# Rotary scores of four decoded sequences on four strips of 32 partitions, scores issued in groups of four

### Which function is being tuned?

```python
def block(args):
    qn, qp, qpos = args
    s = (jnp.einsum('bqhd,bkhd->bhqk', qn, k_nope)
         + jnp.einsum('bqhd,bkd->bhqk', qp, k_pe)).astype(jnp.float32) * scale
    s = jnp.where(kc[None, :] <= (qpos // CHUNK)[:, None], s, NEG)
    p = jax.nn.softmax(s, axis=-1)
    return jnp.einsum('bhqk,bkhd->bqhd', p.astype(v.dtype), v)
```

### What was edited?

The rotary queries and keys of sequences b = 0 to 3 (and 4 to 7) lie on partitions 32 (b mod 4) to 32 (b mod 4) + 31, in one block for each group of four. A new function `rope_scores` issues the four rotary products of a group one after another, each over its 32 partitions and into its own bank; they start the accumulation, and the latent products add to it. The waits for the keys of a group stand in `rope_scores`. Sequences 0 to 3 are scored as before in order, 4 to 6 together at job 3, 7 at job 4. The clears of q_pe and of the upper partitions of cb_p are gone. The loads of sequences 4 to 7 are issued as all keys, then all values; those of 0 to 3 stay in order. VectorE copies new columns of four sequences ahead of the jobs instead of three.

```diff
-                for b in range(DEC_BATCH):
-                    s = b % 4
+                def cached_keys(b):
                     if b >= 4:
                         sp.wait_ge(s_scored, l * JOBS + (J_SB + b - 3))
-                    sp.dma_start(cb_p[0:ROPE, s, 0:PAST], io["cb_p"][l * DEC_BATCH + b]).then_inc(bcache_loaded[s], 16)
+                    sp.dma_start(cb_p[rope_rows(b), b // 4, 0:PAST], io["cb_p"][l * DEC_BATCH + b]).then_inc(bcache_loaded[b % 4], 16)
...
+                for b in range(4):
+                    cached_keys(b)
+                    cached_values(b)
...
+                for b in range(4, DEC_BATCH):
+                    cached_keys(b)
+                for b in range(4, DEC_BATCH):
+                    cached_values(b)
...
-                    pe.wait_ge(bcache_loaded[cs], l * (32 * DEC_BATCH // 4) + 32 * (b // 4 + 1))
-                    pe.wait_ge(s_newcols, l * DEC_BATCH + (b + 1))
-                    out = score_bank(j)[:, 0:KEYS_B]
                     for a in range(KC):
-                        pe.matmul(out, q_lat[:, a, b, :, :], cb_t[:, cs, a, :], start=a == 0, stop=False,
-                                  skip_group_check=True)
-                    last = pe.matmul(out, q_pe[:, b, :, :], cb_p[:, cs, :], start=False, stop=True, skip_group_check=True)
+                        last = pe.matmul(score_bank(j)[:, 0:KEYS_B], q_lat[:, a, b, :, :], cb_t[:, b % 4, a, :], start=False,
+                                         stop=a == KC - 1, skip_group_check=True)
                 last.then_inc(s_scored, 1)
+
+            def rope_scores(l, g):
+
+                for cs in range(4):
+                    pe.wait_ge(bcache_loaded[cs], l * (32 * DEC_BATCH // 4) + 32 * (g + 1))
+                pe.wait_ge(s_newcols, l * DEC_BATCH + 4 * (g + 1))
+                if g > 0:
+                    pe.wait_ge(s_exped, l * JOBS + (J_SB + 4 * g))
+                for b in range(4 * g, 4 * g + 4):
+                    pe.matmul(score_bank(J_SB + b)[:, 0:KEYS_B], q_pe[rope_rows(b), g, :, :], cb_p[rope_rows(b), g, :],
+                              start=True, stop=False, skip_group_check=True)
...
+            def sample_jobs(l):
+
+                rope_scores(l, 0)
+                for j in range(J_SB, J_SB + 3):
+                    score_b(l, j)
+                gate_blocks(l, GATE_SB, range(6, KD))
+                turn_b(l, J_SB)
+                for j in range(J_SB, JOBS):
+                    if j == J_SB:
+                        score_b(l, j + 3)
+                    elif j == J_SB + 3:
+                        rope_scores(l, 1)
+                        for e in range(J_SB + 4, J_SB + 7):
+                            score_b(l, e)
+                    elif j == J_SB + 4:
+                        score_b(l, j + 3)
+                    g, k, n = gate_part(j)
+                    gate_blocks(l, g, range(k, k + n))
+                    pv_b(l, j)
+                    if j + 1 < JOBS:
+                        turn_b(l, j + 1)
```

More of the change, by code:

```diff
@@ L351, in build @@
         cb_v = at("cb_v", [P, 4, KC, KV_LORA], F32, D0)
-        cb_p = at("cb_p", [P, 4, KEYS_B], F32, rstd_off)
+        cb_p = at("cb_p", [P, DEC_BATCH // 4, KEYS_B], F32, rstd_off)
         E0 = D0 + N_QT * SEQ * 4
@@ L369, in build @@
         assert I0 + 2 * KC * KEYS_B * 4 + 4096 <= I0 + 4 * KC * KEYS_B * 4
-        q_pe = at("q_pe", [P, DEC_BATCH, H_B, DEC_SEQ], F32, sum_off)
+        q_pe = at("q_pe", [P, DEC_BATCH // 4, H_B, DEC_SEQ], F32, sum_off)
         new_rows = at("new_rows", [P, P + KV_LORA], F32, sum_off)
@@ L528, in halves, with rope_rows @@
             return four[:, :, :].rearrange("p (a b) t -> p b a t", b=2)[:, n]
+        def rope_rows(b):
+            return slice(b % 4 * ROPE, (b % 4 + 1) * ROPE)
         def two(ap):
@@ L658, in _, with cached_values @@
                         store_gate(n - 3 - UNIT_GB + GATES_A)
-                for b in range(DEC_BATCH):
-                    s = b % 4
+                def cached_keys(b):
                     if b >= 4:
                         sp.wait_ge(s_scored, l * JOBS + (J_SB + b - 3))
-                    sp.dma_start(cb_t[:, s, :, 0:PAST], io["cb_t"][l * DEC_BATCH + b]).then_inc(bcache_loaded[s], 16)
-                    sp.dma_start(cb_p[0:ROPE, s, 0:PAST], io["cb_p"][l * DEC_BATCH + b]).then_inc(bcache_loaded[s], 16)
+                    sp.dma_start(cb_t[:, b % 4, :, 0:PAST], io["cb_t"][l * DEC_BATCH + b]).then_inc(bcache_loaded[b % 4], 16)
+                    sp.dma_start(cb_p[rope_rows(b), b // 4, 0:PAST], io["cb_p"][l * DEC_BATCH + b]).then_inc(bcache_loaded[b % 4], 16)
+                def cached_values(b):
                     if b == 0 or b >= 4:
                         sp.wait_ge(s_pv, l * JOBS + (J_SB + b - 3 if b else J_SB))
[L669 to L674, removed]
+                    sp.dma_start(cb_v[:, b % 4, :, :], io["cb_v"][l * DEC_BATCH + b]).then_inc(bvalues_loaded[b % 4], 16)
+                for b in range(4):
+                    cached_keys(b)
+                    cached_values(b)
+                sp.wait_ge(s_cvn_zero, l + 1)
+                sp.dma_start(cvn[0:DEC_SEQ, :, :], io["new_rows"][l][:, P:P + KV_LORA].rearrange("(b i) n -> i b n", i=DEC_SEQ)
+                             ).then_inc(b_rows_in, 16)
+                load(l * UNITS + (UNIT_MERGE - 1), 1)
+                for b in range(4, DEC_BATCH):
+                    cached_keys(b)
+                for b in range(4, DEC_BATCH):
+                    cached_values(b)
                 store_gate(GATES - 3)
@@ L1429, in score_b @@
                     pe.wait_ge(s_spread, l * H_B + (j - J_B + 1))
-                if j - 4 >= (J_SB if j >= J_SB else J_B):
+                if J_B <= j - 4 and j < J_SB:
                     pe.wait_ge(s_exped, l * JOBS + (j - 3))
@@ L1438, in score_b @@
                     b = j - J_SB
-                    cs = b % 4
-                    pe.wait_ge(bcache_loaded[cs], l * (32 * DEC_BATCH // 4) + 32 * (b // 4 + 1))
-                    pe.wait_ge(s_newcols, l * DEC_BATCH + (b + 1))
-                    out = score_bank(j)[:, 0:KEYS_B]
                     for a in range(KC):
-                        pe.matmul(out, q_lat[:, a, b, :, :], cb_t[:, cs, a, :], start=a == 0, stop=False,
-                                  skip_group_check=True)
-                    last = pe.matmul(out, q_pe[:, b, :, :], cb_p[:, cs, :], start=False, stop=True, skip_group_check=True)
+                        last = pe.matmul(score_bank(j)[:, 0:KEYS_B], q_lat[:, a, b, :, :], cb_t[:, b % 4, a, :], start=False,
+                                         stop=a == KC - 1, skip_group_check=True)
                 last.then_inc(s_scored, 1)
+            def rope_scores(l, g):
[7 more added lines that the diff above has]
+                              start=True, stop=False, skip_group_check=True)
             def turn_b(l, j):
@@ L1918, in _ @@
                 pe.wait_ge(s_sprep_c, l * 4 + 4)
-                jobs(l, J_SB, JOBS, score_b, turn_b, pv_b, 3, GATE_SB, range(6, KD))
+                sample_jobs(l)
                 gate_blocks(l, GATES - 1, range(0, 2))
@@ L2126, in lat_max @@
             def lat_max(l, a):
-                if J_SB <= a < JOBS - 3:
-                    new_columns(l, a + 3 - J_SB)
+                if J_SB <= a < JOBS - 4:
+                    new_columns(l, a + 4 - J_SB)
                 dve.wait_ge(s_scored, l * JOBS + (a + 1))
@@ L2150, in new_columns @@
                 then(chain, dve.tensor_copy(cb_t[:, s, :, PAST:KEYS_B], ckvT[:, :, t0:t0 + DEC_SEQ]))
-                then(newc, dve.tensor_copy(cb_p[0:ROPE, s, PAST:KEYS_B], kpeT[NOPE:QK_B, t0:t0 + DEC_SEQ]))
+                then(newc, dve.tensor_copy(cb_p[rope_rows(b), b // 4, PAST:KEYS_B], kpeT[NOPE:QK_B, t0:t0 + DEC_SEQ]))
             def gate_out(l, g):
@@ L2181, in jobs @@
                         gate_out(l, lead)
-                    if first == J_B and j == first + 1:
+                    if first == J_B and j == first + 1 or first == J_SB and j == first + 3:
                         lat_max(l, j + 1)
-                    if j + 2 < last and (first == J_SB or j > first):
+                    if j + 2 < last and j != (first + 2 if first == J_SB else first):
                         lat_max(l, j + 2)
@@ L2522, in _ @@
                 jobs(l, J_B, J_SB, GATE_B)
[L2524 to L2528, removed]
+                for b in range(4):
+                    then(qpe if b == 3 else chain, dve.tensor_copy(
+                        q_pe[rope_rows(b), :, :, :].rearrange("p g h q -> p h g q"),
+                        qB[r, :, SEQ:T].rearrange("p h (g b q) -> p h g b q", b=4, q=DEC_SEQ)[:, :, :, b]))
                 dve.wait_ge(s_pv, l * JOBS + J_SB)
-                for b in range(3):
+                for b in range(4):
                     new_columns(l, b)
```

### What does the profiler show before the change?

One profiled execution on the slowest core, in us unless ns is written; L12 is line 12 of the kernel. 1 busy time (PEld: TensorE's weight loads), 2 busy tenths in 40 slices (PEclk: granted clock), 3 DMA queues, 4 the chain that ended last, 5 costly groups with the idle time before them and its releaser, 6 DMA issues.

```text
span 1755.2 us, 31426 instructions
## 1 busy us (share of the span) xinstructions
PE 1737.0 (99%) x12102; PEld 1685.7 (96%) x12102; DVE 1024.5 (58%) x1530; ACT 703.7 (40%) x1384; POOL 632.3 (36%) x513
## 2 busy tenths in 40 slices
PE   9999999999999999999999999999999999999997
PEld 8999988999999999999999999789999999999997
DVE  5664455564874564747546535637658564747464
ACT  5154555313433333424431644542244333424344
POOL 2323311344044444544333232114420444544433
PEclk9999999999999999999999999999999999999999
DMA  5233514442223132231222344144322232221312
GB/s 169 94 129 125 153 60 146 135 143 72 72 75 105 55 104 70 85 97 52 82 85 72 105 133 123 54 150 169 102 72 72 85 102 71 81 97 55 102 55 91
DMA packets 65759, 171.04 MB, mean 97 GB/s; under 512 B 8296, under 2 KB 16904, under 8 KB 65608
## 3 DMA queue, kind: packets, MB, share of 16 engines
q1 hardware_dynamic: 64488, 167.47, 29.6%
q10 hardware_dynamic: 1152, 1.97, 0.3%
HBM read 151.42 MB, written 19.82 MB: 98 GB/s over the span
## 4 chain that ended last, share of the span: by engine, by line
PE 91%; DVE 5%; issue 2%; ACT 1%; DMA 0%; POOL 0%; DVEq 0%; SPq 0%; POOLq 0%; ACTq 0%
PE acc L1708 36%; PE acc L1508 13%; PE acc L1785 12%; PE psU L1785 9%; PE acc L1740 4%; PE psS L1785 3%; PE acc L1630 2%; PE acc L1657 1%; PE psU L1456 1%; PE psU L1471 1%; PE psS L1435 1%; PE acc L1435 1%; PE psU L1488 1%; PE acc L1894 1%; PE psS L1371 0%
## 5 line engine op out<-in xcount | busy, mean ns | idle before, releaser
L747 POOL TENSOR_TENSOR w_lo<-w_raw,w_hi 128x512 fp32r<-128x512 f32 x204 | 276.9, 1379 | 601.4 <-ACT w_hi L813 601.4
L813 ACT ACTIVATE w_hi<-w_raw 128x1024 fp32r<-128x1024 f32 (+2 forms) x194 | 174.1, 898 | 415.8 <-PE acc L1708 377.1
L757 POOL TENSOR_TENSOR w_lo<-w_raw,w_hi 128x256 fp32r<-128x256 f32 (+1 forms) x156 | 128.1, 843 | 239.6 <-ACT w_hi L813 239.6
L776 POOL TENSOR_TENSOR s_raw<-w_raw 128x512 f32<-128x512 f32 x72 | 107.8, 1497 | 243.2 <-DVE s_lo L2198 108.6
L2563 DVE TENSOR_TENSOR xT<-acc,xT 128x640 f32<-128x640 f32 x88 | 72.6, 825 | 199.5 <-PE acc L1708 165.1
L835 ACT ACTIVATE s_hi<-s_raw 128x512 fp32r<-128x512 f32 x142 | 89.0, 627 | 136.9 <-POOL s_raw L776 54.1
L1508 PE MATMUL acc<-h_hi,w_hi 128*128 128x320 f32 x512 | 134.8, 344 | 0.0
L2198 DVE TENSOR_TENSOR a_lo<-w_raw,a_hi 128x512 fp32r<-128x512 f32 x108 | 120.7, 1119 | 21.9 <-ACT a_hi L835 21.5
L2198 DVE TENSOR_TENSOR s_lo<-s_raw,s_hi 128x512 fp32r<-128x512 f32 x142 | 109.1, 785 | 38.4 <-ACT s_hi L835 38.2
L1708 PE MATMUL acc<-h_hi,w_hi 128*128 128x320 f32 x512 | 118.3, 312 | 0.9 <-DVE cq_raw L2447 0.9
L1708 PE MATMUL acc<-act_hi,w_hi 128*128 128x320 f32 x518 | 118.3, 309 | 0.0
(11 more groups left out here) (359 smaller groups left out, 4763.1 us busy)
## 6 DMA issues: line engine op xcount, KB each, us to landing
w_raw<-in_w SPq DMA_DIRECT2D x115, 512.0 KB, 3.5
w_raw<-in_w_pairs SPq DMA_DIRECT2D x72, 512.0 KB, 3.5
w_raw<-in_w SPq DMA_DIRECT2D x50, 256.0 KB, 2.6
gates<-gate SPq DMA_DIRECT2D x32, 320.0 KB, 2.2
tmp<-gates SPq DMA_DIRECT2D x32, 320.0 KB, 3.3
w_raw<-in_w SPq DMA_DIRECT2D x32, 320.0 KB, 2.8
cb_t<-in_cb_t SPq DMA_DIRECT2D x16, 256.0 KB, 3.1
cb_v<-in_cb_v SPq DMA_DIRECT2D x16, 256.0 KB, 2.9
```

Source lines behind the costliest of these rows:

```text
L747: ins = pool.tensor_tensor(w_lo[:, s, a:b], w_raw[:, s, a:b], w_hi[:, s, a:b], ALU.subtract)
L757: ins = pool.tensor_tensor(w_lo[:, n % 2, a:b], w_raw[:, n % 2, a:b], w_hi[:, n % 2, a:b], ALU.subtract)
L776: pool.tensor_tensor(part_raw[o][:, :], x, y, op).then_inc(s_sum, 1)
L813: act.activation(w_hi[:, slot, 0:cols], w_raw[:, slot, 0:cols], ACT.Copy).then_inc(s_w_hi, 1)
```

### What were the times without the change?

| | us |
|---|---|
| median of 3 runs | 1757.44 |
| lowest to highest | 1757.29 to 1758.84 |
| profiled execution, its own time | 1757.01 |
| profiled execution, span of its instructions | 1755.2 |
| PE busy | 1737.0 (99%) |
| DVE busy | 1024.5 (58%) |
| ACT busy | 703.7 (40%) |
| POOL busy | 632.3 (36%) |
| PE share of the chain that ended last | 91% |

### What happened to the run time?

Slower: a run takes 0.55% more time than it did.

| | before, us | after, us |
|---|---|---|
| median of 6 runs each | 1757.53 | 1767.53 |
| lowest to highest | 1756.59 to 1758.84 | 1765.72 to 1768.98 |
| profiled execution, its own time | 1757.01 | 1768.98 |
| profiled execution, span | 1755.2 | 1767.2 |

The changed kernel is slower: the ratio is 1.0055, with a 95% interval of 1.0045 to 1.0066. That is 10.0 us by the medians. Of this, 1.2 us pass before the part that the change touches: over the first 25 us the granted clock is 0.93 in the one and 1.00 in the other.

What follows compares the result with a forecast made beforehand. TensorE, busy for 99% of the span, was taken to bound the kernel; -5.4 (strips) + 9.3 (stand) - 0.6 (old waits) = +3.3 us gave 1760.7, and 1.8 for the clock made 1762.5 us, range 1758.0 to 1766.5.

Steps and rivals of the forecast that it cites:

- The stand: TensorE at the first group's wait for sequence 3's keys: idle for 4.3 and 5.0 us, 9.3 us in all.
- The clock: TensorE after its idle time: granted clock may fall to 0.50, some microseconds of half speed per layer; 1.8 us allowed.
- The strips: Decoded sequences' rotary products: four on separate 32-partition strips overlap, 0.5 us per group of four, 5.4 us saved.
- What went away: Decoded sequences' old scores: their waits for the first four sequences' key loads go, 0.6 us taken off.
- way to not slower: Second layer's loads land a microsecond earlier, its 1.5 us wait for exponentials goes, the clock holds: 1758.2 us.
- the groups' schedule or the new order of the later loads: Experiments' rival: scores 4 to 6 together and reordered loads cost the time; 1760 us or more with own waits.

### Why was the prediction right in direction and short in size?

**Main cause.** The change makes the first score of each layer wait for the keys of four sequences instead of one. The fourth sequence's keys are issued behind three loads of values, and TensorE stands for 4.2 and 4.9 us until they land. The granted clock then falls to 0.50, and the products behind the stand run at half speed, which costs 5.7 us more. With the keys issued ahead of the values alone the loss went: 1756.95 us instead of 1767.53. It also went, 1757.92 us, when each of the first four sequences waited for its own keys alone. With useless products put in the way of the stand, which kept the clock at 1.00, the kernel took 1762.74 us.

**The stand: right.** The prediction read from the trace of before that the fourth sequence's keys land at 285.0 and 1151.3 us, some 9.3 us in all after TensorE comes to them, and that no product lies in front of the wait to fill it. The start of the scores that it counted from in the first layer is this line of the chain before:

```profile
280.74 0.92 PE psS L1444 x4
```

The list of waits after shows 9.1 us.

**The clock: the step that failed.** The prediction said that a stand of 4 to 5 us may lose the clock and then "I allow 1.8 us in all"; no row gave that size. The clock fell in both layers and stayed at 0.50 for about 6.8 us each time, read in windows of 0.2 us, with TensorE at work for 6.4 and 5.4 us of it. The 1.8 us would have been 3.6 us of work at half speed, and there were 11.8. That took 5.7 us: the first group and the three scores behind it took 13.1 us in the two layers at the lower clock and 7.4 us with the clock held by useless products. This term alone is 3.9 us short; with it put right the forecast of 1762.5 would have been 1766.4 us. A stand of 2.08 us, in the kernel with the keys ahead, still had a fall of the clock behind it.

**The strips: right in kind, too large in size.** Four products on four strips do overlap: at a clock of 1.00 a group takes 0.67 us in the chain, not four times 0.46 us, which is 1.84. The prediction had 0.5 us and nothing for the change of the array's form. The chain of the kernel after shows the second group in layer 0, undisturbed (L1464 the strips, L1452 the first latent products behind them):

```profile
303.63 0.43 PE psS L1464 x2
...
304.07 0.22 PE psS L1464 x2
...
304.30 1.13 PE psS L1452 x4
```

The first strip records take 0.43 us where the second ones take 0.22, and the four latent records behind take 1.13 instead of 0.92 us. So a group saves 1.84 - 0.67 - 0.21 = 0.96 us here and 0.91 us at the first group (read where useless products kept the clock at 1.00), 3.7 us in both layers and not 5.4. The Trainium skill, in "TensorEngine Tiling (Array Packing)", section Key Properties, says that changing the tiling mode drains TensorE; the trace agrees in that either change costs about 0.2 us. With a lone strip product before each of the first four sequences' latent products, these changes came eight times in a layer and cost 3.0 us in both layers, more than the 1.9 us that the second groups save; that kernel took 1757.92 us.

**What went away: one wait left out.** The prediction took off 0.6 us for the waits of the old scores for single loads. The list of waits of before has 0.6 us for them in one row and 0.4 us in another, but that is idle time of the weight loads. What it cost TensorE's products stands in the chain of before, where four latent records otherwise take 0.92 us:

```profile
283.49 1.14 PE acc L1444 x4
...
1147.63 1.11 PE psS L1444 x4
...
1149.19 0.99 PE acc L1444 x4
```

That is 0.5 us in all, so this term was about right. A wait of 1.5 us for the exponentials in the second layer, which the prediction left out of its sum and kept for its way to not slower, went too; in the new order of scores no such wait shows. It and the waits for loads stand so in the lists of before:

```profile
PEld acc L1444 <- ACT probs L1028: 1.5, 1, 1.5
...
PEld acc L1444 <- DMA cb_p<-in_cb_p: 0.6, 2, 0.4
...
PEld psS L1444 <- DMA cb_p<-in_cb_p: 0.4, 1, 0.4
```

In their place stands a wait of 0.3 us in each layer for the turned probabilities behind the second group.

**The sum.** 9.1 for the stand, 5.7 for the clock, -3.7 for the strips, -2.0 for the old waits and 0.6 for the new one give 9.7 us. The stage of the decoded jobs became 9.7 us longer, and the medians differ by 10.0. The prediction's sum was 5.1 us. Beside the clock's 3.9 us, its other errors nearly cancel, which was luck: the strips (1.7) and the new wait (0.6) made it too low, the wait for the exponentials (1.5) and the stand (0.2) made it too high. The same terms fit the kernel with the keys ahead: 3.3 for its two stands, 1.7 for the clock in one layer, then -3.7, -2.0 and 0.6 give -0.1 us, and its stage is 0.1 us shorter than before.

**The rivals.** That the groups' schedule or the new order of the later loads costs time would have left a loss in the kernel with the keys ahead and in the one where each of the first four sequences waits for its own keys, since both keep the second group and the later loads; the intervals of both hold 1 (0.9988 to 1.0008 and 0.9992 to 1.0012). That full DMA engines slowed the products does not fit: in the kernel after, the DMA share is 0.18 from 288 to 290 us, and the latent records still take twice their time there. What the four strips would bring with keys that are all there was not tried; in the kernel with the keys ahead two stands of 1.2 and 2.1 us and a fall of the clock are still in the time. By the terms above it would be some 5 us less than before, which is an estimate and not shown.

### What carries over to other kernels?

When products are grouped to run side by side, the group starts with the last of its inputs: before grouping, read for each load when it lands against when the engine comes to it, and move the loads that the group needs ahead of those that it doesn't. A stand of a busy TensorE has to be counted twice, for itself and for the slow work behind it, where the trace shows the clock fall; in this kernel the second part was more than half of the first. Narrow products in this kernel also paid about 0.2 us at each change to and from the full array, so they saved only where several stood together.

### What did the runs show of the hardware?

- Work that is thrown away can make a kernel faster: 18 identity products in each layer's wait gave back 4.8 us, since the granted clock stayed at 1.00.
- The clock can fall after a stand is over: at a stand of 2.08 us, the granted clock was still 1.00 when TensorE began again and fell to 0.50 about 0.8 us later. At stands of 4.2 and 4.9 us it had fallen 0.4 and 1.4 us before TensorE began again. Where the stands were 0.75, 1.20 and 1.29 us, it held.
- A change between products on 128 and on 32 partitions leaves TensorE's weight loads idle for 0.19 to 0.36 us, and a lone strip product with the four latent records behind it takes 1.76 us where the full-array products took 1.38 us.
